# A two-block transformer kernel: where the mLSTM's last step and three weight splits stand in the engines' orders

### Which function is being tuned?

```python
def causal_mla(q, k, v):                      # softmax attention, 4 heads, 4 blocks of 128 queries
    ...
        s = jnp.einsum('bhqd,bkhd->bhqk', q_blk, k).astype(jnp.float32)
        s = jnp.where(key_pos[None, :] <= q_pos[:, None], s, -jnp.inf)
        pr = jax.nn.softmax(s, axis=-1).astype(v.dtype)
        return jnp.einsum('bhqk,bkhv->bqhv', pr, v)
...
def first_block(...):
        u = rms_norm(h, attn_pre_norm[i])
        c_q, c_kv, k_rope, m_q, m_k, m_v, m_o, m_i, m_f = split_cols(u @ w_in[i], IN_SIZES)
        q = (rms_norm(c_q, q_norm[i]) @ w_uq[i]).reshape(B, S, MLA_HEADS, QK_HEAD_DIM)
        kv = (rms_norm(c_kv, kv_norm[i]) @ w_ukv[i]).reshape(B, S, MLA_HEADS, QK_NOPE_DIM + V_HEAD_DIM)
        ...
        mla_out = causal_mla(q, k, v)
        qk = jax.nn.silu(causal_dwconv(jnp.concatenate([m_q, m_k], axis=-1), conv_w[i], conv_b[i]))
        ...
        hm = mlstm_chunkwise(mq.reshape(hd), mk.reshape(hd), m_v.reshape(hd),
                             m_i + gate_bias_i[i], m_f + gate_bias_f[i])
        hm = rms_norm(hm, mlstm_norm[i].reshape(MLSTM_HEADS, MLSTM_HEAD_DIM)).reshape(B, S, MLSTM_WIDTH)
        mlstm_out = jax.nn.sigmoid(m_o) * hm
        mix = jnp.concatenate([mla_out, mlstm_out], axis=-1) @ w_out[i]
        h = h + rms_norm(mix, attn_post_norm[i])
        ...
```

### What does the change do?

On GpSimd the low parts of the mLSTM's outputs and of tiles 13 and 14 are gone; VectorE makes them, between the units. Tile 11 is split after the first head's exponentials and product, tile 12's high part is made after the load of the Sqrt table, its low part after the copy of the row sums. The four spreads stand after the transposes of units 0 to 3 in banks 3 and 7, the four products on VectorE in units 1 to 4, the outputs' high parts on ScalarE in 2 to 5 and their low parts in 3 to 6. Tiles 13 and 14 get their high parts in units 6 and 11 and their low parts in 8 and 13. ScalarE loads the Exp table right after the last root. `M_FAC` moves to columns 64 to 79, as columns 48 to 63 are written by the units while the factors are still read.

```diff
--- before.py
+++ after.py
@@ -523,7 +523,7 @@
             return 4 * slot, 4 * (1 - slot)
 
 
-        M_G, M_EM, M_DEN, M_ROOT, M_FAC, V_R = 64, 0, 16, 32, 48, 86
+        M_G, M_EM, M_DEN, M_ROOT, M_FAC, V_R = 64, 0, 16, 32, 64, 86
         G_BANK, ROW_BANK = 5, 2
         CONV_ORDER = [0, 1, 4, 5, 2, 3, 6, 7]
 
@@ -556,7 +556,7 @@
 
         def m_spread_bank(hh):
 
-            return (0, 2, 6, 4)[hh]
+            return 3 + 4 * (hh % 2)
 
         def c_raw(k):
             return (sq[:, 0, 0:S], sq[:, 1, 0:S], rr[:, 1, 0:S])[k]
@@ -661,13 +661,6 @@
             pool.wait_ge(s("sel"), 1)
             pool.affine_select(out=sel, in_=sel, compare_op=ALU.not_equal, fill=1.0, base=0,
                                pattern=[[-1, 4], [0, P]], channel_multiplier=1).then_inc(s("sel"), 1)
-            for hh in range(4):
-                pool.wait_ge(s("m_zhi"), hh + 1)
-                pool.tensor_tensor(z_lo[:, 4 + hh, 0:S], so(hh), z_hi[:, 4 + hh, 0:S].bitcast(f32), ALU.subtract).then_inc(s("m_zlo"), 1)
-            for b in (B_OUT1, B_OUT1 + 1):
-                pool.wait_ge(whi, b + 1)
-                pool.tensor_tensor(w_lo[:, b % 2, :], w_raw[:, b % 2, :], w_hi[:, b % 2, :].bitcast(f32),
-                                   ALU.subtract).then_inc(wlo, 1)
             pool.wait_ge(s("bc"), 4)
             pool_sum(pool, 1, S, META)
             pool_sum(pool, 2, S, META)
@@ -799,6 +792,7 @@
             act.wait_ge(s("gc"), 3)
             act.activation(cols[:, M_EM:M_EM + 16], cols[:, M_EM:M_EM + 16], ACT.Exp).then_inc(s("m_em"), 1)
             m_exps(0)
+            act_next(act, 11)
             v_hi(0)
             v_hi(1)
             m_exps(1)
@@ -816,25 +810,22 @@
             m_high(1)
             m_exps(2)
             m_square(0)
-            act_next(act, 11)
             m_high(2)
             m_exps(3)
             m_square(1)
             m_high(3)
-            act_next(act, 12)
             m_square(2)
             m_square(3)
 
             act_load(act, ACT.Sqrt)
+            act_next(act, 12)
             for j in range(4):
                 act.wait_ge(ps_full, 2 * P_UQ + j + 1)
                 act.activation(a_q(0, j), odd_bank((P_UQ + j // 2) % 2, j % 2), ACT.Copy).then_inc(s("q_hi"), 1)
             act.wait_ge(s("m_var"), 1)
             act.activation(cols[:, M_ROOT:M_ROOT + 16], cols[:, M_ROOT:M_ROOT + 16], ACT.Sqrt, bias=eps[:, 0:1],
                            scale=1.0 / P).then_inc(s("m_root"), 1)
-            for hh in range(4):
-                act.wait_ge(s("m_z"), hh + 1)
-                act.activation(z_hi[:, 4 + hh, 0:S], so(hh), ACT.Copy).then_inc(s("m_zhi"), 1)
+            act_load(act, ACT.Exp)
             for j in range(2):
                 act.wait_ge(s("qr_sum"), j + 1)
                 act.activation(a_q(0, 4 + j), AX[j], ACT.Copy).then_inc(s("q_hi"), 1)
@@ -844,8 +835,6 @@
             for t in range(4):
                 act.wait_ge(ps_full, 2 * (P_UKV + 2) + t + 1)
                 act.activation(a_vt(0, t), k_bank(t), ACT.Copy).then_inc(s("v_hi"), 1)
-            act_next(act, 13)
-            act_next(act, 14)
 
             def mla_exp(u):
                 q = u % 4
@@ -871,6 +860,11 @@
                     mla_exp(u + 1)
                 if u >= 2:
                     mla_out(u - 2)
+                if 2 <= u < 6:
+                    act.wait_ge(s("m_z"), u - 1)
+                    act.activation(z_hi[:, 2 + u, 0:S], so(u - 2), ACT.Copy).then_inc(s("m_zhi"), 1)
+                if u in (6, 11):
+                    act_next(act, B_OUT1 + u // 11)
 
             for j in range(2, 5):
                 act_next(act, B_OUT1 + j)
@@ -1233,6 +1227,7 @@
                                          op0=ALU.mult, op1=ALU.subtract).then_inc(ps_free, 1)
             m_diag(0)
             m_product(0)
+            dve_lo(dve, 11, 1)
             v_low(0)
             m_diag(1)
             v_low(1)
@@ -1249,9 +1244,6 @@
                     m_diag(hh + 1)
                 m_low(hh)
                 m_gate(hh - 1)
-                if hh == 1:
-                    dve_lo(dve, 11, 1)
-            dve_lo(dve, 12, 0)
             m_gate(3)
 
             den, root, fac = (cols[:, a:a + 16].rearrange("p (t r) -> p t r", r=4) for a in (M_DEN, M_ROOT, M_FAC))
@@ -1265,6 +1257,7 @@
                 low(j, j + 1, P_UQ + j // 2, j % 2, a_q(1, j), a_q(0, j))
             dve.wait_ge(s("m_sc"), 4)
             dve.tensor_copy(tmp[0:8, 0:S], ps[0:8, ROW_BANK, :]).then_inc(s("m_rows"), 1)
+            dve_lo(dve, 12, 0)
             dve.wait_ge(s("m_cols"), 1)
             once(dve, "m_den_sb", 1, dve.tensor_copy(root, both[:, :, 0:4]))
             once(dve, "m_f", 1, dve.scalar_tensor_tensor(den, root, -1.0, root, op0=ALU.mult, op1=ALU.max))
@@ -1279,11 +1272,6 @@
             dve.tensor_tensor(fac, den, root, ALU.mult).then_inc(s("m_fac"), 1)
             for o in range(2):
                 dve_take(dve, P_UQ + 2, o, S, AX[o], rope_cs[:, 0, :], odd_bank)
-            for hh in range(4):
-                dve.wait_ge(s("m_spread"), hh + 1)
-                dve.wait_ge(s("m_h"), hh + 1)
-                dve.scalar_tensor_tensor(so(hh), so(hh), smc("mlstm_norm", hh), ps[:, m_spread_bank(hh), :], op0=ALU.mult,
-                                         op1=ALU.mult).then_inc(s("m_z"), 1)
             for o in range(2):
                 dve_take(dve, P_UQ + 3, o, S, tt(2 + o, S), rope_cs[:, 1, :], odd_bank)
             dve.wait_ge(ps_free, 2 * (P_UQ + 4))
@@ -1340,6 +1328,18 @@
                     mla_norm(u)
                 if u >= 2:
                     mla_out(u - 2)
+                if 1 <= u < 5:
+                    hh = u - 1
+                    dve.wait_ge(s("m_spread"), hh + 1)
+                    dve.wait_ge(s("m_h"), hh + 1)
+                    dve.scalar_tensor_tensor(so(hh), so(hh), smc("mlstm_norm", hh), ps[:, m_spread_bank(hh), :], op0=ALU.mult,
+                                             op1=ALU.mult).then_inc(s("m_z"), 1)
+                if 3 <= u < 7:
+                    hh = u - 3
+                    dve.wait_ge(s("m_zhi"), hh + 1)
+                    dve.tensor_tensor(z_lo[:, 4 + hh, 0:S], so(hh), z_hi[:, 4 + hh, 0:S].bitcast(f32), ALU.subtract).then_inc(s("m_zlo"), 1)
+                if u in (8, 13):
+                    dve_lo(dve, B_OUT1 + u // 13, (B_OUT1 + u // 13) % 2)
 
             def out_tiles(b0, p0, ntok):
 
@@ -1348,7 +1348,6 @@
                         dve_lo(dve, b0 + j + 1, (b0 + j + 1) % 2)
                     for o in range(2):
                         dve_take(dve, p0 + j, o, ntok, ac(2 * j + o)[:, T - ntok:T])
-            dve.wait_ge(wlo, B_OUT1 + 2)
             out_tiles(B_OUT1, P_OUT1, S)
             dve_post(dve, 0, S, META, nxt_c0=META, early=lambda: dve_lo(dve, B_MLP1 + 1, (B_MLP1 + 1) % 2))
 
@@ -1821,10 +1820,6 @@
                 last = pe.transpose(ps[:, m_bank(3), 8 * t:8 * t + 8], tmp[0:8, t * P:t * P + P], ident[0:8, 0:8])
             last.then_inc(s("m_cols"), 1)
             gemm(B_UQ, z=c_part, nk=2, sub=2, home=odd_bank)
-            pe.wait_ge(s("m_fac"), 1)
-            pe.wait_ge(s("m_h"), 4)
-            for hh in range(4):
-                pe_spread(pe, m_spread_bank(hh), cols[:, M_FAC + hh:M_FAC + 16], S, 4).then_inc(s("m_spread"), 1)
             gemm(B_UQ, z=c_part, nk=2, sub=3, home=odd_bank)
             for sub in range(2):
                 gemm(B_UKV, z=ckv_part, nk=1, sub=sub, home=odd_bank)
@@ -1834,7 +1829,16 @@
                       lambda x: (w_hi if x == 0 else w_lo)[:, B_UKV % 2, 512:1024], True, True).then_inc(ps_full, 1)
             pe.wait_ge(s("qr_lo"), 2)
             pe.wait_ge(ps_free, 2 * (P_UKV + 2))
-            pe.wait_ge(s("m_z"), 4)
+            pe.wait_ge(s("m_h"), 4)
+            pe.wait_ge(s("m_fac"), 1)
+
+            def mla_spread(hh):
+
+                if hh == 0:
+                    pe.wait_ge(ps_free, 2 * (P_UKV + 4))
+                if hh >= 2:
+                    pe.wait_ge(s("m_z"), hh - 1)
+                pe_spread(pe, m_spread_bank(hh), cols[:, M_FAC + hh:M_FAC + 16], S, 4).then_inc(s("m_spread"), 1)
 
             def mla_s(u):
                 hh, b = divmod(u, 4)
@@ -1876,6 +1880,8 @@
                     mla_pv(u - 1)
                 if u < 16:
                     mla_t(u)
+                if u < 4:
+                    mla_spread(u)
 
             pe.wait_ge(s("a_zlo"), 16)
             pe.wait_ge(s("m_zlo"), 4)
```

### What did one profiled run look like?

How to read it: one execution, slowest core, us unless ns; L and a number is a source line. 1 busy time by engine, 2 the same in 40 slices (tenths; PEclk the granted TensorE clock), 3 DMA queues, 4 the chain that set the end, 5 groups by cost and what they waited for, 6 DMA issues and landing times.

```text
span 2039.8 us, 27463 instructions
## 1 busy us (share of the span) xinstructions
PE 1942.4 (95%) x11390; PEld 1688.7 (83%) x11390; DVE 1052.3 (52%) x1475; ACT 679.8 (33%) x958; POOL 185.3 (9%) x135
## 2 busy tenths in 40 slices
PE   7998898999999999999999999999899989999996
PEld 5876776888888778998898999999899868888885
DVE  7666626434434675767646333433565464343344
ACT  4544424222213354434434131323422233222231
POOL 3000123000000220000012000000300130000002
PEclk9999898999999999999998999999899989999998
DMA  4121111222222221111111322222122222222221
GB/s 176 63 83 42 52 62 62 85 102 96 90 103 83 104 83 63 42 63 42 63 63 62 104 83 97 89 82 103 62 83 102 86 82 83 94 92 103 89 96 41
DMA packets 25906, 166.05 MB, mean 81 GB/s; under 512 B 3792, under 2 KB 4048, under 8 KB 6352
## 3 DMA queue, kind: packets, MB, share of 16 engines
q1 hardware_dynamic: 25808, 164.66, 22.9%
HBM read 162.55 MB, written 2.10 MB: 81 GB/s over the span
## 4 chain that ended last, share of the span: by engine, by line
PE 46%; DVE 4%; ACT 0%; issue 0%; DVEq 0%; ACTq 0%
PE ps L314 15%; PE ps L316 15%; PE ps L315 14%; DVE ps L471 1%; DVE h L484 1%; DVE z_lo L422 1%; PE ps L360 0%; PE ps L1959 0%; PE ps L1961 0%; PE ps L1960 0%; PE ps L354 0%; DVE w_lo L296 0%; ACT w_hi L285 0%; PE ps L341 0%; ACT z_hi L414 0%
## 5 line engine op out<-in xcount | busy, mean ns | idle before, releaser
L314 PE MATMUL ps<-z_hi,w_hi 128*128 128x512 f32 (+1 forms) x1648 | 572.9, 348 | 36.1 <-DVE z_lo L422 34.7
L315 PE MATMUL ps<-z_lo,w_hi 128*128 128x512 f32 (+1 forms) x1648 | 568.3, 345 | 0.0
L316 PE MATMUL ps<-z_hi,w_lo 128*128 128x512 f32 (+1 forms) x1648 | 567.2, 344 | 0.0
L296 DVE TENSOR_TENSOR w_lo<-w_raw,w_hi 128x2048 fp32r<-128x2048 f32 x150 | 343.7, 2291 | 160.3 <-ACT w_hi L285 160.2
L285 ACT ACTIVATE w_hi<-w_raw 128x2048 fp32r<-128x2048 f32 x152 | 289.6, 1906 | 407.3 <-PE ps L316 394.8
L314 PE MATMUL ps<-arena,w_hi 128*128 128x512 f32 (+1 forms) x1140 | 389.0, 341 | 5.9 <-issue 3.5
L315 PE MATMUL ps<-arena,w_hi 128*128 128x512 f32 (+1 forms) x1140 | 388.7, 341 | 0.0
L316 PE MATMUL ps<-arena,w_lo 128*128 128x512 f32 (+1 forms) x1140 | 388.0, 340 | 0.0
L314 PEld LDWEIGHTS ps<-z_hi,w_hi 128*128 128x128 f32 x1648 | 314.5, 191 | 85.4 <-issue 28.5
L316 PEld LDWEIGHTS ps<-z_hi,w_lo 128*128 128x128 f32 x1648 | 314.3, 191 | 39.7
L315 PEld LDWEIGHTS ps<-z_lo,w_hi 128*128 128x128 f32 x1648 | 314.7, 191 | 38.1 <-issue 0.7
(11 more groups left out here) (292 smaller groups left out, 2045.2 us busy)
## 6 DMA issues: line engine op xcount, KB each, us to landing
w_raw<-wstream SPq DMA_DIRECT2D x152, 1024.0 KB, 4.8
h<-xT SPq DMA_DIRECT2D x8, 256.0 KB, 7.1
out<-h SPq DMA_DIRECT2D x8, 256.0 KB, 2.0
rope_cs<-pT SPq DMA_DIRECT2D x1, 512.0 KB, 5.5
acc<-pos SPq DMA_DIRECT2D x1, 256.0 KB, 2.8
acc<-lam SPq DMA_DIRECT2D x1, 128.0 KB, 8.7
sm<-small SPq DMA_DIRECT2D x1, 86.0 KB, 2.6
h<-metaT SPq DMA_DIRECT2D x1, 64.0 KB, 9.1
```

What stands on the lines that cost most here:

```text
L296: dve.tensor_tensor(w_lo[:, slot, :], w_raw[:, slot, :], w_hi[:, slot, :].bitcast(f32), ALU.subtract).then_inc(wlo, 1)
L314: pe.matmul(dst, wh, zh, start=(k == 0), stop=False)
L315: pe.matmul(dst, wh, zl, start=False, stop=False)
L316: last = pe.matmul(dst, wl, zh, start=False, stop=(k == nk - 1))
```

### How fast was the old version?

| what | value |
|---|---|
| time, median of 3 runs | 2040.85 us (2040.66 to 2041.22) |
| the profiled execution's own time | 2041.62 us |
| its span | 2039.8 us |
| PE, DVE, ACT, POOL busy in the span | 1942.4, 1052.3, 679.8, 185.3 us |
| 160 to 170 us: PE busy, DVE busy, granted clock | 8.13, 7.09, 1.00 |
| 170 to 180 us | 7.55, 6.63, 0.86 |
| 200 to 210 us | 7.91, 7.75, 0.83 |
| 210 to 220 us | 5.19, 5.82, 0.74 (POOL 8.72 in 2 instructions) |
| 220 to 230 us | 8.97, 6.38, 0.75 |
| 230 to 240 us, 240 to 250 us | 8.98, 6.77, 1.00; 8.95, 6.74, 1.00 |
| 250 to 260 us | 6.49, 5.89, 1.00 |

### What was expected?

TensorE was taken as the limit outside 160 to 265 us, inside it as following VectorE and ScalarE chains; 2.5 + 3.8 + 7.1 - 8.2 = 5.2 us gained gives 2035.6 us, 2030 to 2039.5 in 8 of 10 cases.

### What happened to the run time?

The edit hardly moved the run time (-0.44%).

The changed kernel takes 2031.31 us (median of 10 runs, 2028.35 to 2037.22), the kernel before, in 10 runs, 2040.70 us (2038.32 to 2041.44). The ratio is 0.9956, with a 95% interval of 0.9948 to 0.9964: 9.4 us less by the medians. The profiled execution took 2033.26 us, 2 us above its kernel's median, and its span is 2031.5 us.

The account below looks back on a forecast made before the run.

Parts of the forecast that it names:

- gained in the mLSTM's loop: mLSTM loop, 160 to 180 us: tile 11's 3.4 us of wait and split leave TensorE's chain; 2.5 us counted as gained.
- the spreads' leaving: Between two low-rank products before the MLA's units: four spreads taking 3.84 us of TensorE leave; 3.8 us gained.
- the MLA's start: First MLA units: output-weight splits, table load and slow scaling go; unit 4 scaled at 221.7 instead of 228.83 us, 7.1 gained.
- paid between the units: MLA units: moved VectorE, ScalarE and TensorE work partly falls into gaps; about 8.2 us lost in all.
- where 5 was forecast: First seven MLA units: 5 us net of slack lost to the work inserted there.
- Tile 13's low part: MLA unit 8: VectorE's low part there costs 1.3 us.
- tile 14's low part: MLA unit 13: VectorE's low part there costs 1.9 us.
- the scaling of 3.30 us: MLA's start: a 128x256 scaling takes 3.30 us, a later one 0.35, while GpSimd is busy 8.72 us of 10.

### Why was the prediction right in the direction and too small?

The forecast was 2035.6 us, 2030 to 2039.5, from 2.5 us gained in the mLSTM's loop, 3.8 by the spreads' leaving, 7.1 at the MLA's start and 8.2 paid between the units. Measured were 2031.31 against 2040.70 us: the range held, but the kernel gained 9.4 us and not 5.2. Most of the difference is the first term, the loop's.

**The main cause of the 9.4 us is that the splits of tiles 11 and 12 left the mLSTM loop's chain.** With these two moved alone the kernel took 2034.79 us against 2040.49 us, 5.7 us less (ratio 0.9971, 0.9960 to 0.9981). In the profiled executions 3.4 us of it are the split of tile 11 itself, and 2.2 us went with TensorE's clock.

1. *The splits in the loop, forecast 2.5 us, were mis-sized: with them alone moved, the loop and all that follows up to the units were 5.6 us shorter.* The forecast took the 4.3 us that TensorE idled from 160 to 180 us as the bound and 3.4 us (a wait of 1.12 us for ScalarE's high part and VectorE's 2.29 us for the low part of tile 11) as what leaves the chain. The chain did give the whole 3.4 us: the loop's last low part stood 38.3 us behind its first triangular addition and stands 34.8 us behind it. Left out was the clock. After a stretch in which TensorE was busy 0.63 us of 2, the last head's products ran at a granted clock of 0.50. With the splits moved no window from 160 to 182 us is under 1.00. The profile before showed 0.86 for 170 to 180 us, and the sum gave it nothing. That the clock is kept is in part chance: of three profiled executions with the old loop it fell there in two, of five with the new loop in none. The one with the old loop that kept it took 70.91 us up to the units in place of 73.13.

2. *The spreads' leaving, forecast 3.8 us, was right before the units.* With spreads and products put back alone the stretch before the units was 3.7 us longer. Between the units they cost 1.6 us; that it is less than 3.7 fits with TensorE working there in part where it would wait for VectorE, which was not shown apart. By the stretches their move is worth 2.1 us in all; the times (2034.15 with them back against 2031.31) agree, but do not settle it.

3. *The MLA's start, forecast 7.1 us, gave 8.3.* From the first maximum to the scaling of unit 4 it took 18.8 us. With only the start changed it took 10.5 us: the forecast had taken the steady 10.4 us for the first four units, and with nothing put between them they took 9.3. In the changed kernel it takes 12.0 us, as spreads and products now lie in it.

4. *What is paid between the units, forecast 8.2 us, came to 8.4, but in other parts.* Up to the scaling of unit 4 it is 1.5 us (12.0 against 10.5), and in units 4 to 8 1.7 us (12.11 against 10.37 in the steady stretch before), together 3.2 where 5 was forecast. Tile 13's low part cost 1.1 us (11.47 in units 8 to 12), forecast 1.3. From unit 12 to the end 12.35 us became 16.46: tile 14's low part in unit 13 cost 4.1 us, forecast 1.9. It made TensorE wait 2.83 us for the transposed scores' low part, and the granted clock then stood at 0.50, which makes 0.71 over 240 to 250 us. With that split laid behind the last unit the kernel took 2026.58 us, 4.7 us less, at a clock of 1.00. That the sum of this step came out is luck: one part was 1.8 us too high and another 2.2 us too low.

So steps 3 and 4 cancel: all 16 units took 51.87 us before and 52.05 after, where the forecast had them 1.1 us longer. The MLA's start changed alone, GpSimd keeping the low parts, gave 2040.03 us against 2040.49, nothing. With VectorE making them it gave 2037.17 us against 2040.22.

The forecast put the scaling of 3.30 us beside GpSimd's work. That is borne out: it takes 0.35 us now, and also with only the start changed, where GpSimd makes the two low parts later. But GpSimd's absence is no cause of the 9.4 us that the runs show: with GpSimd back for tiles 13 and 14, in the units, the kernel took 2029.57 us. What it means that GpSimd no longer makes the mLSTM outputs' low parts was not tested alone.

### What carries over to other kernels?

Look first for side work, here a split of 2.3 us, inside a chain that the limiting engine follows, and move it to where that engine has work of its own that nothing holds up: behind the last unit tile 14's split cost nothing that the trace shows, in unit 13 it cost 4.1 us. Price a wait of TensorE with what its clock may do after it; in three executions a wait of 2.8 us was followed by a granted clock of 0.50 and a further loss of 2.2, 2.6 and 3.6 us. A gain at the start of a pipelined loop is worth what the work pushed into the loop leaves of it, and a run of that part alone shows this, as it did here with 2040.03 us against 2040.49.

### What did the runs show of the hardware?

A scaling on VectorE from SBUF to SBUF stood still until a subtraction on GpSimd ended. In the run of the MLA's start alone, GpSimd worked from 225.89 to 230.42 us and the scaling from 226.89 to 230.71 (3.82 us, otherwise 0.49); then GpSimd from 243.88 to 248.43 and the scaling from 245.34 to 248.53 (3.19 us, otherwise 0.29). In the kernel before GpSimd's two splits ended at 220.30 us, and the slow scaling at 220.45. The Trainium skill, "SBUF — State Buffer", section "Who interferes with whom", states that a VectorE instruction in a two-port mode, which a tensor_scalar may enter, and a GpSimd instruction lock the shared ports for a whole instruction, so that the later one fully blocks. By that rule the scaling waits for GpSimd's end, and the traces agree, with 0.1 to 0.3 us between the two ends.

The granted clock can take either course on the same code. With tile 11 still split inside the mLSTM's loop, two kernels that are equal up to unit 6 of the MLA took 72.97 and 70.91 us from the loop's first triangular addition to the MLA's first maximum. In the first the granted clock was 0.50 in the last head (176 to 178 us) and again at 204 to 206 us; in the second it stayed at 1.00, though TensorE was busy 0.00 us from 176 to 178 us. About 1.5 us of the difference lie behind the first fall and 0.5 behind the second. The changed kernel's ten runs reach over 8.9 us, those of before over 3.1 us; the share of the clock in that was not separated.
